# Experts in pairs: two experts per round on the column halves of the tensor engine, ranked by token count

## The diff under test

Experts are split into two lanes of 8, ranked in each by token count. A round now serves two experts, one of each lane with the same rank: slots 0 to 63 belong to lane 0's and slots 64 to 127 to lane 1's. Rank 0 has three such rounds (192 tokens), ranks 1 to 4 two, ranks 5 to 7 one: 14 rounds that always run. Tokens beyond an expert's capacity go to additional rounds of one expert with 128 slots, run only if used. Each matmul of gate/up and down becomes two, one per expert, each with 64 stationary columns, on the two column halves of the array; the moving operand (512 weight columns) is as wide as before. Weights of a pair are loaded once, for all its rounds, by plain transfers of SyncE whose source address comes from a register, into four buffers (two pairs); they are issued when the ranking is known. GpSimd keeps the gathers of rows and the additions. The routing chain after the counts is written anew (counts by a scan, ranking by the eight-maximum operation, slots by integer masks).

```diff
-        CAP = (2 * T - NEXP) // P + NEXP
+        NL = NEXP // 2
+        RANK_CAP = [192] + [128] * 4 + [64] * 3
+        PAIR_ORDER = [1, 2, 3, 4, 5, 0, 6, 7]
+        SLOTS64 = [x // HALF_P for x in RANK_CAP]
+        ROUND_PAIR = [n for n, j in enumerate(PAIR_ORDER) for _ in range(SLOTS64[j])]
+        ALWAYS = len(ROUND_PAIR)
+        SINGLES, CAP = ALWAYS + 2, ALWAYS + 10
...
-        ALWAYS, SINGLES = 14, 19
+        def buffer_of(i, l):
+            return 2 * (ROUND_PAIR[i] % 2) + l
+        def pair_before(i):
+            return LAST_ROUND[ROUND_PAIR[i] - 2]
...
+        def weight_loads(sp):
+            sp.wait_ge(*at("sum_started"))
+            def pair_loads(i):
+                lanes = range(2) if i < ALWAYS else range(1)
+                expert = []
+                for l in lanes:
+                    if i == 0 and l == 0:
+                        sp.wait_ge(*at("dve_did", "ranked"))
+                    if i < ALWAYS:
+                        rank = NL * l + PAIR_ORDER[ROUND_PAIR[i]]
+                        expert.append(sp.value_load(ranked_i[0:1, rank:rank + 1], min_val=0, max_val=NEXP * (T + 1) - 1) & (NEXP - 1))
...
+                    if i >= FIRST_ROUND[2] and l == 0:
+                        sp.wait_ge(*at("pe_did", ("gu", pair_before(i))))
+                    sp.dma_start(wgu[buffer_of(i, l)].unsqueeze(1), wgu_rows[:, bass.ds(expert[l], 1)])                         .then_inc(*up16(f"gu_landed{ROUND_PAIR[i] % 2}", i))
+                if i >= FIRST_ROUND[2]:
+                    sp.wait_ge(*at("pe_did", ("down", pair_before(i))))
+                for l in lanes:
+                    sp.dma_start(wdn[buffer_of(i, l)].unsqueeze(1), wdn_rows[:, bass.ds(expert[l], 1)])                         .then_inc(*up16(f"down_landed{ROUND_PAIR[i] % 2}", i))
...
-            def fetch_weights(i):
-                s = i % 2
-                if i >= 2:
-                    pool.wait_ge(*at("pe_did", ("gu", i - 2)))
-                g.indirect_dma_start(wgu[:, s, :, :].rearrange("p k n -> p (k n)"), None, wgu_rows,
-                                     bass.IndirectOffsetOnAxis(ap=weight_u[:, i:i + 1], axis=0)).then_inc(*up16(f"gu_landed{s}", i))
...
+            def lanes_of(i):
+                return [(0, slice(0, HALF_P)), (1, slice(HALF_P, P))] if i < ALWAYS else [(0, slice(0, P))]
...
-                pe.wait_ge(*at(f"gu_landed{s}", i))
+                if i == FIRST_ROUND[ROUND_PAIR[i]]:
+                    pe.wait_ge(*at(f"gu_landed{ROUND_PAIR[i] % 2}", i))
...
-                    x = T_.matmul(ps[2 + s][:, :], hT[:, s, c, :], wgu[:, s, c, :], start=(c == 0), stop=(c == KD - 1))
+                    for l, rows in lanes_of(i):
+                        x = T_.matmul(ps[2 + s][rows, :], hT[:, s, c, rows], wgu[buffer_of(i, l)][:, c, :],
+                                      start=(c == 0), stop=(c == KD - 1))
...
-                        x = T_.matmul(ps[5 + hf][:, :], actT[:, s, c * P:(c + 1) * P], wdn[:, s, c, hf * 512:(hf + 1) * 512],
-                                      start=(c == 0), stop=(c == 1))
+                        for l, rows in lanes_of(i):
+                            x = T_.matmul(ps[5 + hf][rows, :], actT[:, s, c * P:(c + 1) * P][:, rows],
+                                          wdn[buffer_of(i, l)][:, c, hf * 512:(hf + 1) * 512], start=(c == 0), stop=(c == 1))
```

More of the change, by code:

```diff
@@ L1276, in build @@
         ENDLESS = 1e30
-        CAP = (2 * T - NEXP) // P + NEXP
+        HALF_P = P // 2
+        NL = NEXP // 2
[5 more added lines that the diff above has]
+        SINGLES, CAP = ALWAYS + 2, ALWAYS + 10
+        ROUND_PAIR += [8 + i for i in range(CAP - ALWAYS)]
+        FIRST_ROUND = {n: ROUND_PAIR.index(n) for n in ROUND_PAIR}
+        LAST_ROUND = {n: i for i, n in enumerate(ROUND_PAIR)}
+        SLOT_BASE = [P * FIRST_ROUND[PAIR_ORDER.index(r)] for r in range(NL)]
         GATE1, SHIFT2, SCALE2, GATE2 = range(4)
@@ L1293, in build @@
         actT = carve(2 * DE).rearrange("p (s n) -> p s n", s=2)
-        wgu = carve(2 * KD * FE, at_=0).rearrange("p (s k n) -> p s k n", s=2, k=KD)
+        out_rows = carve(NT * D, at_=0).rearrange("p (t n) -> p t n", t=NT)
+        wgu = [carve(KD * FE, at_=o).rearrange("p (k n) -> p k n", k=KD) for o in (0, KD * FE, 2 * KD * FE, FIRST0)]
+        assert 3 * KD * FE <= 2 * KD * 512 + 4 * D and FIRST0 + KD * FE <= FIRST0 + NT * D
+        wdn = [wdn01[:, 0], wdn01[:, 1]] + [x.rearrange("p k t -> p (k t)")[:, 0:2 * D].rearrange("p (k n) -> p k n", k=2)
+                                            for x in (catBC[:, :, :], rkvT[:, 2, :, :])]
         hrow = h2
@@ L1312, in build @@
         slot_gate, slot_group = [take(CAP) for _ in range(2)]
-        tokid = take(NT)
+        tokid1 = take(2 * NT)
         first_slot = take(CAP)
-        prio16, prio4, step128, tile_no, part_no = take(NEXP), take(4), take(NT), take(CAP), take(1)
+        prio16, prio4, exp_no = take(NEXP), take(4), take(NEXP)
+        rank_step = take(2 * NL).rearrange("p (w r) -> p w r", w=2)
+        lane_base, exp_step = take(NEXP), take(NEXP)
+        run_keep = take(NT * NEXP)
+        over_no = take(CAP - ALWAYS)
         b_router_bc = take(NEXP)
@@ L1319, in build @@
         used_i = take(1).bitcast(I32)
-        weight_u, token_u, sum_u = [take(CAP).bitcast(U32) for _ in range(3)]
+        ranked_i, over_expert_i = take(NEXP).bitcast(I32), take(CAP - ALWAYS).bitcast(I32)
+        token_u, sum_u = [take(CAP).bitcast(U32) for _ in range(2)]
         spare_row = take(1)
         take = region(arena[:, YTM0:YTM0 + NT * DA])
-        logit, sel, masked, pick1, pick2, prod, prefix, tot = [take(NT * NEXP) for _ in range(8)]
+        wide = rkvT[:, 2, :, :].rearrange("p k t -> p (k t)")[:, 2 * D:2 * D + 512]
+        logit, sel, masked, pick1, pick2, prod, prefix, run = [take(NT * NEXP) for _ in range(8)]
+        picks = arena[:, YTM0 + 3 * NT * NEXP:YTM0 + 5 * NT * NEXP]
         pairs = take(NT * 4 * 6).rearrange("p (t g i) -> p t g i", t=NT, g=4)
@@ L1327, in build @@
         rmax, rsum, p1, p2 = [take(NT) for _ in range(4)]
[L1328 to L1334, removed]
+        key, ranked, over_end = [take(NEXP) for _ in range(3)]
+        excess_i, over_i = [take(NEXP).bitcast(I32) for _ in range(2)]
+        behind = take(NEXP * NL).rearrange("p (e r) -> p e r", e=NEXP)
+        of_expert = take(3 * NEXP).rearrange("p (w e) -> p w e", w=3)
+        of_pick = take(3 * 2 * NT).rearrange("p (w s) -> p w s", w=3)
+        pos_i, in_half_i, code_i, place_i, round_i = [take(2 * NT).bitcast(I32) for _ in range(5)]
+        at_pos, main_code, over_code, is_over = [take(2 * NT) for _ in range(4)]
+        in_tile = take(2 * NT * 2 * CAP).rearrange("p (s w i) -> p s w i", w=2, i=CAP)
         spare = take(CAP)
@@ L1361, in early_loads @@
             sp.dma_start(wout[:, 5:7, :], w[:, 1:3, :]).then_inc(*up16("w_out_rest"))
-        GATHERS = [f"{n}_landed{s}" for n in ("gu", "down", "rows") for s in range(2)] + ["row_added"]
-        ALWAYS, SINGLES = 14, 19
+        GATHERS = [f"{n}_landed{b}" for n in ("gu", "down") for b in range(2)] + ["rows_landed0", "rows_landed1", "row_added"]
+        def buffer_of(i, l):
+            return 2 * (ROUND_PAIR[i] % 2) + l
+        def pair_before(i):
+            return LAST_ROUND[ROUND_PAIR[i] - 2]
         def if_used(eng, used, i, run):
             before = dict(counts.total)
-            with eng.If(used > i):
+            with eng.If(used > P * (i - ALWAYS)):
                 run()
@@ L1380, in if_used, with over_used, each @@
                         eng.sem_inc(counts.sem(n), by)
[L1382 to L1390, removed]
-        def all_tiles(eng, run):
-            used = tiles_used(eng)
-            run(0, SINGLES, lambda i, step: each_tile(eng, used, i, step))
-            if_used(eng, used, SINGLES, lambda: run(SINGLES, CAP, lambda i, step: step(i)))
+        def all_tiles(eng, run):
+            used = []
+            def over_used():
+                if not used:
+                    eng.wait_ge(*at("dve_did", "used"))
+                    used.append(eng.value_load(used_i[0:1, :], min_val=0, max_val=P * (CAP - ALWAYS)))
+                return used[0]
+            def each(i, step):
+                if i >= ALWAYS:
+                    if_used(eng, over_used(), i, lambda: step(i))
+                else:
+                    step(i)
+            run(0, SINGLES, each)
+            if_used(eng, over_used(), SINGLES, lambda: run(SINGLES, CAP, lambda i, step: step(i)))
         def scan_done(eng):
@@ L1418, in post_loads @@
             sp.dma_start(wr_sb, A["w_router"].rearrange("(k p) e -> p k e", p=P)).then_inc(*up16("vectors_landed"))
-            sp.dma_start(b_router_bc, A["b_router"].rearrange("(o e) -> o e", o=1).to_broadcast([P, NEXP])) \
-                .then_inc(*up16("vectors_landed", "second norm"))
+            for h in range(2):
+                sp.dma_start(b_router_bc.rearrange("p (l h i) -> p h l i", l=2, h=2)[:, h],
```

(154 more changed lines are left out.)

60 lines of the change are left out of this document (17 added, 43 removed).

## The computation

```python
def _moe(h, lp):                       # 640 tokens x 1024
    probs = jax.nn.softmax((ht @ lp['w_router']).astype(jnp.float32), axis=-1)
    sel = probs + lp['b_router'].astype(jnp.float32)
    grp_score = lax.top_k(sel.reshape(-1, N_EXPERT_GROUPS, EXPERTS_PER_GROUP), TOP_K)[0].sum(-1)
    best = jnp.argmax(grp_score, axis=-1)
    ...                                # top 2 inside the best group, gates normalised
        gu = jnp.einsum('td,edf->tef', hb, lp['moe_w_gu'])      # 1024 -> 2 x 256
        g_, u_ = jnp.split(gu, 2, axis=-1)
        act = jax.nn.silu(g_) * u_ * gb[..., None]
        return jnp.einsum('tef,efd->td', act, lp['moe_w_down']) # 256 -> 1024
```

## The kernel as it stood

| what | value |
|---|---|
| time, median of 3 (lowest, highest) | 927.86 us (926.18, 928.24) |
| span of the profiled execution | 931.5 us |
| tiles of the expert loop (token-row gathers, each x1 per tile) | 18 |
| bytes of GpSimd's transfers (q0) over the span | 75.50 MB |
| first operation of the routing on VectorE | 647.86 us |
| operation that gives the slot of each place, and first row gather | 673.21 us, 673.66 us |
| first gate/up matmul | 680.89 us |
| issue of the last row addition | 906.83 us |
| issue of the first read of the sums | 914.15 us |

### Its profile

How to read it: one execution, slowest core, us unless ns; L and a number is a source line. 1 busy time by engine, 2 the same in 40 slices (tenths; PEclk the granted TensorE clock), 3 DMA queues, 4 the chain that set the end, 5 groups by cost and what they waited for, 6 DMA issues and landing times. The chain is left out here.

```text
span 931.5 us, 18114 instructions
## 1 busy us (share of the span) xinstructions
PE 793.6 (85%) x7510; PEld 491.0 (53%) x7510; DVE 492.6 (53%) x1072; ACT 266.4 (29%) x563; POOL 94.3 (10%) x110
## 2 busy tenths in 40 slices
PE   2889999999999679789898979996289999999940
PEld 1544565666554567667677844555244444444410
DVE  0221099945289878869997743524603333333322
ACT  1241113034453855646645401211010000000003
POOL 4000000000000000000000000000123333333120
PEclk9999999799999879779999999997579999999985
DMA  9882055052240000000000285121279999999747
GB/s 344 309 244 90 1 182 180 1 211 71 82 151 24 2 29 3 3 5 3 9 5 7 96 327 184 46 90 68 91 295 372 355 360 363 354 354 357 232 94 248
DMA packets 42362, 145.33 MB, mean 156 GB/s; under 512 B 6031, under 2 KB 8598, under 8 KB 37398
## 3 DMA queue, kind: packets, MB, share of 16 engines
q0 software_dynamic: 10368, 75.50, 23.6%
q1 hardware_dynamic: 31668, 68.56, 20.6%
q10 hardware_dynamic: 242, 0.08, 0.0%
HBM read 125.22 MB, written 19.43 MB: 155 GB/s over the span
## 5 line engine op out<-in xcount | busy, mean ns | idle before, releaser
L695 PE MATMUL banks<-arena 128*128 128x512 f32 x304 | 157.1, 599 | 0.0
L1940 PE MATMUL banks<-arena 128*128 128x512 f32 x288 | 129.4, 603 | 1.1 <-ACT arena L1564 1.1
L694 PEld LDWEIGHTS banks<-arena 128*128 128x128 f32 x304 | 56.9, 192 | 69.3 <-issue 69.1
L1940 PEld LDWEIGHTS banks<-arena 128*128 128x128 f32 x288 | 55.6, 194 | 71.3 <-issue 69.5
L1812 DVE TENSOR_TENSOR arena<-arena,banks 128x256 f32<-128x256 f32 x18 | 7.6, 420 | 111.7 <-ACT arena L1570 105.8
L1963 PE MATMUL banks<-arena 128*128 128x512 f32 x144 | 65.1, 595 | 1.6 <-DVEq L1380 1.6
L694 PE MATMUL banks<-arena 128*128 128x128 f32 x304 | 60.6, 281 | 0.0
L1570 ACT ACTIVATE arena<-banks 128x256 f32<-128x256 f32 x18 | 6.9, 385 | 180.9 <-PE banks L1940 180.9
L552 DVE SCALAR_TENSOR_TENSOR arena<-arena 128x640 f32<-128x640 f32 x60 | 48.8, 886 | 0.0
L695 PEld LDWEIGHTS banks<-arena 128*128 128x128 f32 x304 | 46.5, 193 | 0.0
L2274 PE MATMUL banks<-arena 128*128 128x512 f32 x80 | 37.0, 617 | 7.8 <-ACT arena L211 6.2
(11 more groups left out here) (348 smaller groups left out, 1420.3 us busy)
## 6 DMA issues: line engine op xcount, KB each, us to landing
arena<-in_ada_w_dram SPq DMA_DIRECT2D x11, 2048.0 KB, 9.1
arena<-in_w_in_dram SPq DMA_DIRECT2D x5, 2048.0 KB, 9.9
arena<-modulations SPq DMA_DIRECT2D x8, 512.0 KB, 7.9
sum_rows<-arena SPq DMA_DIRECT2D x5, 512.0 KB, 2.6
h_rows<-arena SPq DMA_DIRECT2D x5, 512.0 KB, 3.6
arena<-sum_rows SPq DMA_DIRECT2D x5, 512.0 KB, 6.3
out_dram<-arena SPq DMA_DIRECT2D x5, 512.0 KB, 2.6
arena<-in_ada_w_dram SPq DMA_DIRECT2D x2, 1024.0 KB, 16.6
```

Source lines behind the costliest of these rows:

```text
L694: T_.matmul(ctx_[:, 0:P], w, h1T[:, k, 0:P], start=(k == 0), stop=(k == KD - 1))
L695: x = T_.matmul(lat[:, :], w, h1T[:, k, P:T], start=(k == 0), stop=(k == KD - 1))
L1940: x = T_.matmul(ps[2 + s][:, :], hT[:, s, c, :], wgu[:, s, c, :], start=(c == 0), stop=(c == KD - 1))
```

## Forecast, written ahead of the run

The prediction took TensorE and the transfers both as full in the expert loop, so time had to come off both: 927.9 - 47 + 4 = 885 us, with 874 to 908 in 8 of 10 cases.

## Timing with the edit

The edit saved 3.8% of the run time.

The changed kernel takes 891.39 us (887.3 to 893.65, 4 runs) against 928.05 us before (926.18 to 928.71): a ratio of 0.9619 with a 95% interval of 0.9591 to 0.9647, 36.7 us less. Its profiled span is 888.2 us. The page counts 14 transfers of token rows each way where there were 18, so no additional round was needed: 14 rounds took the place of 18 tiles.

A forecast was written before the change was run, and what follows sets the result against it.

The forecast's parts named there:

- 4 us back for losses: Whole kernel: 2 us on the first row gather plus 2 us on narrower slack before the last pairs.
- the main step: Expert loop: rounds fall from 18 to 14 at nearly the same price, taking off 4 x 11.74 = 47 us.
- matmuls with 128 moving columns elsewhere in the kernel: The scan: records of two lines start 0.01 us apart, the next 0.10 us later; a pair costs about one.
- its slowest case: Gate/up and down: halves do not overlap at 512 moving columns, 149 us more, about 1030 us; slower given 0.05.
- a little lost between half and full width: Expert loop: changing between half and full width costs a little, giving rounds of about 12 us.
- called them full: Old expert loop: transfers taken as full, like TensorE, at 364 GB/s and a share of 1.02.
- the smaller traffic: Expert loop: 65 MB instead of 75.5, some 179 us at 364 GB/s, fitting with prefetch from about 660 us.
- No additional rounds: Expert loop: each excess over an expert's slots adds about 12 us; none likeliest, one or two possible.
- The first row gather, put at 2 us: Loop start: the first row gather shares the engines with the weight prefetch, costing 2 us.
- Slack before the last pairs, put at 2 us: Late in the expert loop: narrower slack before the last pairs costs 2 us.

## Afterwards

### Why the prediction was right, and where it was not

The forecast was 885 us: four rounds fewer at 11.74 us each, and 4 us back for losses. Measured were 891.39 us, and the main step holds.

**The cause.** The kernel is faster because TensorE goes through 14 rounds instead of 18 and a round costs almost the same, 11.89 us instead of 11.74. That rests on two 64-column matmuls on opposite halves of the array running side by side. The trace shows it directly (starts 0.01 us apart, pairs every 0.43 us). A kernel with the same matmuls, but one expert's gate/up wholly before the other's, had rounds of 17.08 us and took 953.72 us. The forecast took the overlap from matmuls with 128 moving columns elsewhere in the kernel, which did not settle it for 512, and named no overlap as its slowest case; at 512 they overlap when the two experts alternate. The Trainium skill says in "TensorEngine Tiling (Array Packing)", section "Key Properties", that tiles of the array work independently, with weight loads and matmuls of different tiles in parallel; the traces agree, with the 0.43 us per pair. The same list says that a change of the tiling mode drains the engine; no run here isolates such a drain. I had expected a little lost between half and full width: the period grew by 0.15 us and the row transposes from 1.05 to 1.16 us, about 2 us in the loop.

**The transfers did not set the round.** The forecast called them full, from a DMA share of 1.02, and so credited the smaller traffic as something that had to come off too. That step failed. In a variant of the old kernel each tile's gate/up gather brought 1 MB instead of 2 MB. The gathers then took longer to land (median 12.6 us instead of 9.8), and still the period stayed at 11.74 us, with TensorE busy for 39.88 of 40 us; the time was 932.8 us. The share read 1.04 at 265 GB/s there, 1.02 at 364 GB/s in the old loop and 1.02 at 434 GB/s under the new kernel's prefetch, so it did not make 364 GB/s the most that could be moved. Loading the weights once per expert gave no time by itself in the steady loop. It keeps the bytes of a round with two experts down: two experts' weights of 3.15 MB each, loaded anew for every round, and 1.05 MB of rows in and out would be 7.35 MB, by estimate 17 to 20 us at the measured 434 to 364 GB/s and so longer than a round. No run did that.

**No additional rounds.** The forecast allowed for experts with more tokens than their slots hold. No extra round ran: the trace has 14 gathers of rows.

**The first row gather, put at 2 us, cost 7.2.** It took 11.62 us instead of 4.43 from issue to use, since 12.6 MB of prefetched weights had been issued ahead of it and what was left of them kept the transfer engines busy (434 GB/s). With the second pair's loads held until the first rows had landed it took 5.79 us and the first gate/up came 5.8 us sooner after the routing began; the kernel took 886.89 us. The Trainium skill, "DMA: Bandwidth & Descriptors", section "Queues, rings and completion order", says that each transfer engine alternates between the queues that have work for it; these runs agree in that the gather on GpSimd's queue, issued at 666.64, landed at 678.26, while the last load on SyncE's queue, issued before it at 659.31, took 30.8 us to land.

**Slack before the last pairs, put at 2 us, cost 9.0, and by another mechanism.** The forecast asked whether weights would land in time. They did; what came late was a gather of rows, because GpSimd's next gather stood behind an addition, for which GpSimd waited 12.65 us until the previous one had landed. TensorE idled 4.17 us and then ran about 5 us at half clock, so one round cost 18.76 us and another 13.98. With each gather issued ahead of the addition the loop became 7.4 us shorter (163.02 to 155.64 us), and the kernel took 885.84 us. Why the additions landed that late (14.7 us for the one issued at 791.45, where the median before was 8.9) was not tested. The down weights of one pair and all weights of the next, 8.4 MB, were issued between 789.89 and 801.84, and the transfers ran at 328 to 393 GB/s around the stall; but in the old kernel with the smaller gathers the additions took 11.1 us (median) at 265 GB/s, so the rate alone does not explain it.

**A gain I had not put in.** From the last gate/up to the reading of the sums it is 27.8 us instead of 33.35. VectorE had the last result the same 18.8 us after that gate/up started in both kernels; but before, the last addition was issued 7.2 us after this result (899.6 to 906.83), and after, 1.8 us (862.9 to 864.69). Two of GpSimd's additions at the end of the old loop, and a gather between them:

```profile
872.83 1.60 POOL L1497 DMA_INDIRECT sum_rows<-arena,loraT  x1 [0.30 <-issue]
887.54 0.98 POOL L1484 DMA_INDIRECT arena<-in_moe_w_down_dram,loraT  x1 [13.10 <-issue]
888.82 1.57 POOL L1497 DMA_INDIRECT sum_rows<-arena,loraT  x1 [0.30 <-DVEq L1380]
```

By both programs GpSimd waits, from the 14th tile or round on, for each addition to land before it issues anything more. The old one has four tiles behind that point. The addition issued at 872.83 took 13.3 us to land, so the next one went out only at 888.82, behind a gather of weights and 6.4 us after its result was ready (882.41), and the last two (898.43 and 906.83) each after the one before had landed. The new one has no round behind that point. That is read from the trace and the program; no run took the wait out.

So the sum was -47 + 4 = -43 us, and by the traces it is -47.0 for the four rounds, +1.9 for the period, +9.0 for the long rounds, +7.2 for the first gather, -5.6 at the tail, -1.8 for routing and end, and -0.8 left over: -37.1. The losses were 18.1 us instead of 4, and 8.2 us came back where I had looked for nothing. That the forecast missed by only 6.4 us is in part luck: the main term was right, but the two errors behind it, 14.1 us and 8.2 us, had opposite signs.

### What to carry to other kernels

Where tiles of 128 rows are half empty and the tensor engine sets the pace, two of them with different weights can share a pass if each needs at most 64 stationary columns and their matmuls alternate (11.89 us a round here, 17.08 without alternation); look in the trace for another place in the kernel that does this, and read the distance between starts. Before counting saved bytes as saved time, cut the bytes alone, and look at the landing times with it: a busy share near 1 did not mean that transfers were what the loop waited for, and fewer bytes did not land sooner. When loads move to another queue they compete with what stays; issue the short transfer that the next matmul needs ahead of anything in its queue that can wait (7.4 us of the loop here).

### What the runs showed of the hardware that was not expected

- Matmuls on opposite column halves do not start in the order of the program. In the kernel that ran one expert's matmuls ahead of the other's, down had two matmuls (four records) of one expert before two of the other, and the second expert's first record started with the first's (760.99 and 761.00), not after its four. In gate/up, with 16 records of one before 16 of the other, the overlap was small: 12.24 us, where none would be 32 x 0.43 = 13.8 and full overlap 7.0, so by estimate some four records of the second half went beside the last of the first. The Trainium skill ("TensorE: Matmul & The Clock Gate", section "The mechanism") has matmuls strictly first in, first out, in start as in end; for the starts on two column halves this trace says otherwise, and it decides here.
- A DMA share near 1 says that transfers were under way all the time, not how many bytes they moved: it read 1.02 at 364 GB/s in the old loop, 1.04 at 265 GB/s with the smaller gate/up gathers, and 1.02 at 434 GB/s with 12.6 MB of plain loads issued. With those gathers of 64 partitions instead of 128, half the bytes took longer to land (median 12.6 us instead of 9.8).
- Code that had not changed took up to 6.7 us more or less from trace to trace: the new kernel and its three variants, alike up to that point, reach the first routing operation between 640.20 and 646.92 us. A difference of spans has to be taken from a common point.
